# Expert outputs weighted on the chip and added to the residual in DRAM by accumulating stores; the gather issued first; slots laid in steps of four

## The edit

- The routing weight of each slot is computed by small matmuls (`slot_w`) and applied by ScalarE as the scale of the copy to `ey`.
- Each store adds its half rows to x1, which lies in `xs` in DRAM, instead of writing them to `ys`; `ys` is gone. Each store waits until the store before it has landed.
- In the loop, the gather of the pair after next is issued ahead of both stores and ahead of the copies of their row numbers.
- Slots are laid over partitions in steps of four in place of eight. Empty slots get a row number out of range by a constant and no longer by a sum with their slot number, which takes two matmuls, four copies and two vector steps out of the routing; two warming matmuls ahead of the experts are gone, 32 small ones for `slot_w` are new.
- At the end one row per token is loaded and normalised; the eight weighted adds are gone, and ScalarE touches the square root ahead of the loads.

```diff
-            V.tensor_copy(spread[:, :].rearrange("p (s a b) -> p s a b", s=2, b=8),
-                          ident.rearrange("p (s b a) -> p s a b", s=2, b=8)).then_inc(S["spread_set"], 1)
-            for part, s in ((slice(0, SLOTS), 0), (slice(SLOTS, P), 1)):
-                TS(to_128[:, part].rearrange("p (a b) -> p a b", b=8),
-                   cst[:, C_Q:C_Q + SLOTS].rearrange("p (b a) -> p a b", b=8), float(s * SLOTS), None, ALU.add)\
+            for s in range(2):
+                for h in range(0, SLOTS, 32):
+                    TS(to_128[:, s * SLOTS + h:s * SLOTS + h + 32].rearrange("p (e i) -> p e i", i=4),
+                       cst[:, C_Q + h:C_Q + h + 32].rearrange("p (i e) -> p e i", i=4), float(s * SLOTS), None, ALU.add)\
...
-            step(TTo(filled[:, :], st[1][:, 0:RUNS], slot_of[:, :], ALU.add))
-
-            step(TS(past[:, :], filled[:, :], float(T), -float(T), ALU.is_ge, ALU.mult))
-            step(TTo(row_x[:, :], past[:, :], filled[:, :], ALU.add))
+            step(TS(row_x[:, :], st[1][:, 0:RUNS], float(T), None, ALU.add))
             dve.sem_inc(S["rows_ready"], 1)
...
-                A(ey[s][:, :], mm[s][1][:, :], ACT.Copy).then_inc(S["y_copied"], 1)
+                A(ey[s][:, :], mm[s][1][:, :], ACT.Copy, scale=slot_w[:, s, ds(i, 1)]).then_inc(S["y_copied"], 1)
...
-            def store(i, s):
+            def store(i, s, before):
...
                 n = 2 * i + s
+                pool.wait_ge(*before)
                 pool.wait_ge(S["y_rows"], n + 1)
                 pool.wait_ge(S["y_copied"], n + 1)
                 pool.sem_inc(S["y_store"], 1)
                 nc.gpsimd.indirect_dma_start(
-                    ys_halves, bass.IndirectOffsetOnAxis(ap=item_rows[s][:, :], axis=0), ey[s][:, :], None,
-                    bounds_check=4 * T - 1, oob_is_err=False).then_inc(y_st[s], 16)
+                    xs_halves, bass.IndirectOffsetOnAxis(ap=item_rows[s][:, :], axis=0), ey[s][:, :], None,
+                    bounds_check=2 * T - 1, oob_is_err=False, compute_op=ALU.add).then_inc(y_st[s], 16)
...
             with pool.Fori(1, pairs) as i:
+                fetch_pair(i + 2)
                 store_rows(i, 0, 16 * i)
+                store(i, 0, (y_st[1], 16 * i))
                 store_rows(i, 1, 16 * i)
-                fetch_pair(i + 2)
-                store(i, 0)
-                store(i, 1)
+                store(i, 1, (y_st[0], 16 * i + 16))
...
             for t in range(TT):
-                sp.dma_start(got[0][t][:, :], ys[t * P:(t + 1) * P, :]).then_inc(gathered[t], 16)
+                sp.dma_start(x_back[:, t, :], xs[t * P:(t + 1) * P, :]).then_inc(gathered[t], 16)
...
-                    for k in range(2):
-                        STT(x_back[:, t, :], got[k][t][:, :], wgt[k][:, t:t + 1], x_back[:, t, :], ALU.mult, ALU.add)\
-                            .then_inc(S["both_added"] if k else S["first_added"], 1)
```

More of the change, by code:

```diff
@@ L53 @@
 WARM = 4
-WARM_ROWS = 2
 CREDIT = 2
@@ L150, in build @@
         o = [R6 + 6 * KB]
-        kept_from = R7 - 1472
+        kept_from = R7 - 1632
         def small_tile(name, shape, dt=F32):
@@ L183, in build @@
         eidx = [small_tile(f"eidx{k}", [P, TT]) for k in range(2)]
-        wgt = [kept_tile(f"wgt{k}", [P, TT]) for k in range(2)]
+        wgts = small_tile("wgts", [P, 2, TT])
+        wgt = [wgts[:, k, :] for k in range(2)]
         ehots = small_tile("ehots", [P, 2, TT, E])
@@ L195, in build @@
         pq = small_tile("pq", [P, 2, TT])
-        value = small_tile("value", [P, 2, TT])
-        filled = small_tile("filled", [P, RUNS])
-        past = small_tile("past", [P, RUNS])
+        is_x = small_tile("is_x", [P, 2 * TT, RUNS])
+        is_w = small_tile("is_w", [P, 2 * TT, RUNS])
         row_y = kept_tile("row_y", [P, 2, RUNS], U32)
+        slot_w = kept_tile("slot_w", [P, 2, RUNS])
         row_x = kept_tile("row_x", [P, RUNS], U32)
@@ L203, in build @@
         to_128 = small_tile("to_128", [P, P])
-        spread = small_tile("spread", [P, P])
-        slot_of = small_tile("slot_of", [P, RUNS])
-        half_of = small_tile("half_of", [P, 2, RUNS])
         itemf = small_tile("itemf", [P, ITEMS])
@@ L224, in build @@
         gfin_sb = at("gfin_sb", [P, D], F32, R7 + 16 * KB)
-        got = [[at(f"got{k}{t}", [P, D], F32, R0 + 4 * KB * (k * TT + t)) for t in range(TT)] for k in range(2)]
         junk = at("junk", [P, D], F32, R0 + 32 * KB)
@@ L229, in build @@
         xs = nc.dram_tensor("xs", [T, D], F32, kind="Internal").ap()
-        ys = nc.dram_tensor("ys", [2 * T, D], F32, kind="Internal").ap()
-        ys_halves = ys.rearrange("r (j f) -> (r j) f", j=2)
+        xs_halves = xs.rearrange("r (j f) -> (r j) f", j=2)
         def bank(name, shape):
@@ L255, in build @@
             y_ps y_copied x1T_ready x1_sq_ready x1_sq_summed lgT_ready wr_ld wr_scaled preset_done
-            both_added final_root first_added fin_ready out_done w_piece_ready found_ready rows_ps
+            final_root  fin_ready out_done w_piece_ready found_ready rows_ps
             rows_ready x_rows y_rows x_fetch y_store w_hi_half hp_hi_ready hp_lo_ready gate_scaled
-            value_scaled xg_clear first_rows xgT_half x_stored x_back_ld
-            spread_set slots_ps slots_ready""".split()
+            value_scaled xg_clear first_rows xgT_half x_stored
+""".split()
         S = {n: sem(n) for n in names}
@@ L378, in _ @@
                 sp.wait_ge(w13_ld[0][h], landed(E // RING13))
-            sp.dma_start(x_back[:, :, :], xs.rearrange("(t p) d -> p t d", p=P)).then_inc(S["x_back_ld"], 16)
             sp.dma_start(gfin_sb[:, :], gfin.partition_broadcast(P)).then_inc(S["gfin_ld"], 16)
@@ L563, in _ @@
             last.then_inc(S["logits_ps"], 1)
-            pe.wait_ge(S["spread_set"], 1)
-            nc.tensor.matmul(mm[1][0][:, 0:RUN], spread[:, :], cst[:, C_SLOT:C_SLOT + RUN],
-                             start=True, stop=True).then_inc(S["slots_ps"], 1)
             pe.wait_ge(S["hot_ready"], 1)
@@ L574, in _ @@
             for a in range(2 * TT):
-                last = nc.tensor.matmul(st[1][:, 0:RUNS], is_q[:, a, :], is_item[:, a, :],
+                last = nc.tensor.matmul(st[1][:, 0:RUNS], is_q[:, a, :], is_x[:, a, :],
                                         start=(a == 0), stop=(a == 2 * TT - 1))
@@ L582, in _ @@
                         last = nc.tensor.matmul(mm[1][1][j * SLOTS:(j + 1) * SLOTS, s * RUNS:(s + 1) * RUNS],
-                                                is_q[:, a, at_s], is_item[:, a, :],
+                                                is_q[:, a, at_s], is_x[:, a, :],
                                                 start=(a == 0), stop=(a == 2 * TT - 1))
             last.then_inc(S["rows_ps"], 1)
-            for _ in range(WARM_ROWS):
-                nc.tensor.matmul(mm[0][1][:, :], ident, cst[:, 0:T], start=True, stop=True)
+            pe.wait_ge(S["found_ready"], 2)
+            for s in range(2):
+                at_s = slice(s * SLOTS, (s + 1) * SLOTS)
+                for a in range(2 * TT):
+                    for j in range(2):
+                        last = nc.tensor.matmul(mm[0][1][j * SLOTS:(j + 1) * SLOTS, s * RUNS:(s + 1) * RUNS],
+                                                is_q[:, a, at_s], is_w[:, a, :],
+                                                start=(a == 0), stop=(a == 2 * TT - 1))
+            last.then_inc(S["rows_ps"], 1)
             pe.wait_ge(S["tab_ready"], 1)
@@ L857, in _ @@
                 A(h2[:, t, :], x_tok[:, t, :], ACT.Copy, scale=rstd[:, t:t + 1]).then_inc(S["h2_ready"], 1)
-            act.wait_ge(S["slots_ps"], 1)
-            act.wait_ge(S["preset_done"], 6)
-            for part, s in ((slice(0, SLOTS), 0), (slice(SLOTS, P), 1)):
-                slots = mm[1][0][part, 0:RUN].rearrange("p (i s) -> p s i", s=2)
-                A(slot_of[part, :], slots[:, s, :], ACT.Copy).then_inc(S["slots_ready"], 1)
-                A(half_of[part, :, :], slots, ACT.Copy, scale=2.0, bias=float(s)).then_inc(S["slots_ready"], 1)
             act.wait_ge(S["exp_wanted"], 1)
@@ L867, in _ @@
             act.wait_ge(S["exp_wanted"], 2)
-            A(wgt[1][:, :], wgt[1][:, :], ACT.Exp).then_inc(S["exp_ready"], 1)
+            A(wgt[1], wgt[1], ACT.Exp).then_inc(S["exp_ready"], 1)
             A(small[:, 3:4], eps_ln, ACT.Sigmoid)
@@ L883, in copy_T, with copy_y @@
                 A(eactT[s][:, :, :].rearrange("p a b -> p (a b)"), st[s][:, 0:2 * P], ACT.Copy).then_inc(S["eactT_ready"], 1)
-            def copy_y(n, s, stored):
+            def copy_y(n, s, stored, i):
                 if stored is not None:
@@ L889, in copy_y @@
                 act.wait_ge(S["y_ps"], n + 2)
-                A(ey[s][:, :], mm[s][1][:, :], ACT.Copy).then_inc(S["y_copied"], 1)
+                A(ey[s][:, :], mm[s][1][:, :], ACT.Copy, scale=slot_w[:, s, ds(i, 1)]).then_inc(S["y_copied"], 1)
             up_sigmoid(0, 0)
+            act.wait_ge(S["rows_ready"], 3)
```

(80 more changed lines are left out.)

## What the kernel has to compute

```python
x = x + mixer_block(x, ...)                       # x1 in what follows
x = x + hier_moe(rms_norm(x, norm_ffn), ...)      # top-1 group, then top-2 experts in it
return rms_norm(x, norm_final)

# hier_moe: top_w (softmax of two logits, times the group's probability) weights two experts per token
yb = (silu(xe @ w1[e]) * (xe @ w3[e])) @ w2[e]    # per block of slots of one expert
y = segment_sum(yb * slot_w[:, None], slot_tok)   # each token: the sum of its two weighted rows
```

## Where the time went without the edit

| what | value |
|---|---|
| median of three runs | 1178.27 us (1178.09 to 1179.32) |
| the profiled execution | 1178.87 us, span 1177.0 us |
| TensorE matmul busy | 1090.4 us (93%) |
| VectorE, ScalarE, GpSimd busy | 450.8, 287.7, 408.7 us |
| moved by DMA | 287.99 MB, mean 245 GB/s |
| queue of the indirect DMAs (q0) | 6304 packets, 11.84 MB, 2.7% of 16 engines |
| store of expert rows, issue to landing | 2.6 / 8.3 / 12.4 us (least, median, most) |

### Profiler output for the unedited kernel

One profiled execution on the slowest core, in us unless ns is written; L12 is line 12 of the kernel. 1 busy time (PEld: TensorE's weight loads), 2 busy tenths in 40 slices (PEclk: granted clock), 3 DMA queues, 4 the chain that ended last, 5 costly groups with the idle time before them and its releaser, 6 DMA issues.

```text
span 1177.0 us, 14610 instructions
## 1 busy us (share of the span) xinstructions
PE 1090.4 (93%) x4914; PEld 680.7 (58%) x4915; DVE 450.8 (38%) x703; ACT 287.7 (24%) x366; POOL 408.7 (35%) x381
## 2 busy tenths in 40 slices
PE   7999999999999999999999599997999997798890
PEld 5888888888788888888876343332333332232230
DVE  5999999544365235432122531100111110011005
ACT  6323232213354243432231301110111110010012
POOL 5454575455685344554552001110121111111010
PEclk9999999999999999999999789998999998999895
DMA  6223322222323133222249879999999999999975
GB/s 231 97 82 108 107 72 107 107 87 92 107 107 108 70 144 107 89 99 107 73 177 416 322 294 426 426 425 428 426 428 425 426 427 428 427 428 426 419 289 220
DMA packets 35311, 287.99 MB, mean 245 GB/s; under 512 B 6784, under 2 KB 6928, under 8 KB 16336
## 3 DMA queue, kind: packets, MB, share of 16 engines
q1 hardware_dynamic: 28400, 273.66, 57.6%
q0 software_dynamic: 6304, 11.84, 2.7%
q10 hardware_dynamic: 576, 2.10, 0.4%
HBM read 283.36 MB, written 15.73 MB: 254 GB/s over the span
## 4 chain that ended last, share of the span: by engine, by line
PE 75%; DMA 16%; issue 3%; POOL 3%; DVE 2%; ACT 0%; SPq 0%; POOLq 0%; ACTq 0%; DVEq 0%
PE mm L400 15%; PE mm L401 15%; PE mm L399 15%; PE mm L617 15%; DMA ew<-in_w 14%; PE mm L629 9%; POOL w_lo L929 2%; PE tr L598 1%; POOL sqv_sum L971 1%; PE st L607 1%; PE st L524 1%; DVE x_back L1492 1%; DMA got<-ys 1%; DMA xg<-hs,row_x 1%; DMA xt<-in_xT 1%
## 5 line engine op out<-in xcount | busy, mean ns | idle before, releaser
L929 POOL TENSOR_TENSOR w_lo<-w_raw,w_hi 128x512 fp32r<-128x512 f32 x216 | 281.7, 1337 | 243.8 <-ACT w_hi L693 243.8
L617 PE MATMUL mm<-ew,xgT 128*64 128x512 f32 x1152 | 262.6, 598 | 2.1 <-issue 1.6
L399 PE MATMUL mm<-h_hi,w_hi 128*128 128x512 f32 x576 | 225.4, 391 | 0.0
L400 PE MATMUL mm<-h_lo,w_hi 128*128 128x512 f32 x576 | 224.3, 389 | 0.0
L401 PE MATMUL mm<-h_hi,w_lo 128*128 128x512 f32 x576 | 224.3, 389 | 0.0
L629 PE MATMUL mm<-ew,eactT 128*64 128x512 f32 x576 | 141.8, 638 | 32.1 <-DMA ew<-in_w 31.1
L617 PEld LDWEIGHTS mm<-ew,xgT 128*64 128x64 f32 x1152 | 79.7, 137 | 155.1 <-issue 154.9
L1480 DVE TENSOR_TENSOR eup<-mm,esig 128x256 f32<-128x256 f32 x36 | 15.3, 425 | 399.2 <-ACT esig L878 399.2
L1162 DVE SCALAR_TENSOR_TENSOR tr<-zb_pad,par,tr 128x512 f32<-128x512 f32 x232 | 154.8, 752 | 0.0
L693 ACT ACTIVATE w_hi<-w_raw 128x2048 fp32r<-128x2048 f32 x54 | 103.2, 1912 | 114.2 <-PE mm L401 112.3
L399 PEld LDWEIGHTS mm<-h_hi,w_hi 128*128 128x128 f32 x576 | 108.2, 188 | 23.4 <-issue 0.7
(11 more groups left out here) (265 smaller groups left out, 1177.3 us busy)
## 6 DMA issues: line engine op xcount, KB each, us to landing
ew<-in_w SPq DMA_DIRECT2D x93, 2048.0 KB, 29.3
w_raw<-in_stream SPq DMA_DIRECT2D x54, 1024.0 KB, 4.8
ew<-in_w SPq DMA_DIRECT2D x12, 512.0 KB, 9.2
w_raw<-in_stream SPq DMA_DIRECT2D x4, 512.0 KB, 9.0
xt<-in_xT SPq DMA_DIRECT2D x4, 512.0 KB, 8.6
x1T<-in_xT POOLq DMA_DIRECT2D x1, 2048.0 KB, 10.5
xs<-x_tok SPq DMA_DIRECT2D x8, 256.0 KB, 6.9
hs<-h SPq DMA_DIRECT2D x4, 512.0 KB, 5.3
```

Source lines behind the costliest of these rows:

```text
L399: nc.tensor.matmul(acc[:, :], w_hi[s][:, j, k, :], hi[:, k, :], start=(k == 0), stop=False)
L400: nc.tensor.matmul(acc[:, :], w_hi[s][:, j, k, :], lo[:, k, :], start=False, stop=False)
L617: last = nc.tensor.matmul(mm[s][0][j * SLOTS:(j + 1) * SLOTS, :], xgT[:, k, s * SLOTS:(s + 1) * SLOTS], ew13[w][k // 4][:, k % 4, j, :], s ...
L929: last = TTo(w_lo[s][:, :, at_k, :], w_raw[s][:, :, at_k, :], w_hi[s][:, :, at_k, :].bitcast(F32), ALU.subtract)
```

## Timing with the edit

About level: a run takes 0.38% less time than it did.

The changed kernel takes 1173.59 us (median of six runs, 1173.21 to 1174.84) against 1178.24 us (1177.7 to 1179.32): ratio 0.9962, interval 0.9949 to 0.9975. It is faster by 4.65 us, where 9 were forecast. The profiled execution has a span of 1172.1 us against 1177.0.

The account below looks back on a forecast made before the run. The prediction took the weight stream to bound the kernel from 700 to 1117 us. Its terms, tail, routing, accumulate and layout, summed as 1178.3 - 9 - 1 + 4 - 3, about 1169 us, range 1158 to 1183.

Parts of the forecast that it names:

- The tail, 9 us earlier: After the last weights: 2 MB loaded, no adds, table load moved ahead; scaling ends near 1165 us, 9 us earlier.
- a last tile at 1160 us and 3.4 us behind it: At the kernel's end: last tile lands near 1160 us, then square, root and scaling take about 3.4 us.
- The routing, 0.5 to 1 us: Between the row sums and the gather's start: three of four steps go, 0.5 to 1 us off the chain.
- The accumulate, 4 to 5 us: In the weight stream: stores also read destination rows; at half as much again per store, stream ends 4 to 5 us later.
- the prediction's other side: In the weight stream: accumulate triples a store's engine time, 19 us more, tail's 10 us don't pay: 1187 us; slower 0.20.
- The layout, some 3 us: In the weight stream: moving slots over partitions could even out the engines, some 3 us back; rates show no uneven load.
- The waits of stores for one another: In the loop: stores land in 8.3 us at the median against 11 us for an item's products, so should rarely bind.

## Afterwards

### Why the prediction was only half right

The prediction said 1169 us, range 1158 to 1183, as the sum of a shorter tail (-9), routing (-1), the accumulate (+4) and the layout (-3). The kernel took 1173.59 us, a gain of 4.65 us where 9 were forecast.

**The main cause of the outcome.** Two gains and one cost, all three larger than the net. With the accumulate left out of the stores and the layout of slots put back, the rest of the change gains 9.5 us (1170.0 us, ratio 0.9919 to the kernel before). The layout in steps of four then gains 5.3 us (1164.92 us with plain stores, 0.9874). The accumulate takes back 10.4 us (0.9962); the us are the ratios' differences times 1178.2, and each ratio is known to some 0.002, 2.4 us. Sum -9.5 - 5.3 + 10.4 = -4.4, and 4.65 were measured. The accumulate was forecast at 4 us: its 10.4 us are the main reason why the gain fell short, and the layout made up for a part of that. The accumulating stores need the other parts: with them and the old layout the kernel takes 1187.3 us, with them and the gather issued in its old place 1201.1 us, both slower than before.

- *The tail, 9 us earlier:* right. From the end of the last wait for weights to the end it was 60.4 us, and is 52.2. (The forecast's own figures, a last tile at 1160 us and 3.4 us behind it, add up to 1163.4 and not to 1165; from the last tile's landing to the end of the scaling it took 4.4 us.)
- *The routing, 0.5 to 1 us:* right as far as the gather, and not sure behind it. Of the three vector steps between the row sums and the gather two are gone (the forecast said three of four), and the gather is issued 0.6 us earlier against the logits. In the profiled execution nothing was left of it at the end of the first products, 42.2 us behind the logits as in the kernel before: TensorE ran the first transposes and products at a lower mean clock (0.62 in place of 0.70 from 660 to 700 us). In two other executions with the same routing (the gather put back; plain stores with the old layout) the clock rose earlier, to 0.98 and 0.96 of full speed from 690 to 692 us where it was still 0.50 here, and it was 41.6 and 41.8 us. With the warming matmuls put back, the 48 products took 10.52 us in place of 12.07, but the matmuls delayed their start by 2.3 us, and the kernel took 1174.33 us: no gain.
- *The accumulate, 4 to 5 us, "if an accumulating store costs half as much again":* this term was mis-sized, and is the step that failed. An added half row takes 0.183 us of a DMA engine, a plain one 0.081 as half of a shared packet and 0.085 alone: 2.2 times, neither half as much again nor the three times of the prediction's other side. That is 13.9 us more per engine over the kernel. The stream runs at full engines, so most of it shows: 419 GB/s in place of 426 from 700 to 1080 us, and 10.4 us of time.
- *The layout, some 3 us, "nothing in the rates shows an uneven load":* right in sign, too small, and the reason given was a wrong reading. On the kernel before, the layout alone gave 1171.4 us, a ratio of 0.993, at the same 427 GB/s. A full stream keeps its rate while engines drift apart: those with few rows move later loads. What shows the drift is how much of later loads has landed when the awaited one is complete: 6.3 MB of weights were left to land with steps of eight, 9.1 MB with steps of four, and with steps of eight one half of the awaited load landed 11.4 us ahead of the other half. The more the rows cost, the more an even spread is worth: 11.8 us with accumulating stores.
- *The waits of stores for one another, "should rarely bind":* wrong, though in the new order it cost TensorE nothing that the profile shows. With adding stores GpSimd waited 24 times from 700 to 1150 us for a store to land, 168.9 us in all; with plain stores twice, 20.4 us. The forecast compared one plain landing (8.3 us; an added one takes 10.9) with one item's products, and left out the ring of store, store and gather. With the gather put back between the copies of row numbers and the stores, a round takes 28.5 us against some 23.4 us of products, TensorE waits 43.7 us for gathered rows, and the kernel takes 1201.1 us. The order of issue, of which the prediction said nothing, was the condition for the gain with accumulating stores.

Why steps of eight are uneven can be worked out from the layout. With them, slot q of an item lies on partition 8 (q mod 8) + q div 8 of its half; with steps of four, groups of four partitions hold slots that are equal modulo 8. An item holds 1024 / 36 = 28 filled slots of 64 on average, in its first places. The Trainium skill, "DMA: Bandwidth & Descriptors", section on the descriptor swizzle, gives for a transfer of 128 partitions that engine = 8 * (partition >> 6) + ((partition >> 2) & 7). By that rule steps of eight put slots 0 to 31 on every second engine and slots 32 to 63 on the others, and steps of four spread any filled prefix over all 16. The traces agree in what they can show: with steps of eight, eight of the 16 parts of the awaited load landed 11.4 us or more ahead of the other eight, and with steps of four all 16 landed within 8.2 us. They don't name the engine of a part or a packet, so that it is every second engine is argued and not shown.

Open: the order of issue was not tried with plain stores, so what it is worth without accumulates isn't known, and the 9.5 us of the rest were not split into tail and order by a run; that the last wait for weights ends at 1116.45 us there and at 1116.57 us in the kernel before, and that the rest of the span is then 51.3 against 60.4 us, puts nearly all of it into the tail. Accumulating stores without their waits were not tried.

### What to carry to other kernels

A DMA that adds is work for the same engines that stream the weights: size it by the engine time of its packets, not by bytes, and ask what it removes behind the stream. Full DMA engines and a steady rate don't prove an even load: compare how far apart the parts of an awaited load land, and what has landed out of turn when it completes, and spread the valid rows of a gather or scatter over the engines before anything else, since here that alone was worth more than the whole change. When transfers are made to wait for one another, write down the ring of issues on that queue, with the landings in it, and compare its round with the round of the engine it feeds.

### What the hardware showed that was not expected

- Two plain stored half rows of 2 KB went as one packet of 4096 B in 0.161 us, and one alone took 0.085 us; an added half row went alone, in 0.183 us. GpSimd also spends longer on the issue: 1.58 us in place of 1.00 us.
- Half rows that fall out of bounds cost next to nothing: an 8 B packet of 0.009 us (median).
- A store that adds lands 10.9 us after its issue at the median from 760 to 1120 us, a plain one 8.3 us.
